# Recurrent branch interleaved with attention, and expert weights stored eight neighbouring rows to a partition

**Trace summary.** One profiled execution on the slowest core, in us unless ns is written; L12 is line 12 of the kernel. 1 busy time (PEld: TensorE's weight loads), 2 busy tenths in 40 slices (PEclk: granted clock), 3 DMA queues, 4 the chain that ended last, 5 costly groups with the idle time before them and its releaser, 6 DMA issues.

```text
span 4632.6 us, 55460 instructions; the slowest of 8 cores (4540.7 to 4632.6 us)
## 1 busy us (share of the span) xinstructions
PE 3132.2 (68%) x17104; PEld 1512.1 (33%) x17104; DVE 1928.5 (42%) x3606; ACT 1620.5 (35%) x2822; POOL 982.3 (21%) x997
## 2 busy tenths in 40 slices
PE   5600333333322699888998989864899898888973
PEld 5300111111101344444444434442444444443431
DVE  2200444444436334333343113484555555444548
ACT  4200444444442345444455321231333333332310
POOL 0100333333320000000000000033444444333433
PEclk8755666666666889999899579977999999999865
DMA  8699993443354999999999021325876888889348
GB/s 284 152 115 109 110 111 72 80 82 72 73 98 59 115 114 114 113 114 114 114 113 114 1 64 44 124 99 164 311 263 245 272 290 284 298 276 276 111 151 312
DMA packets 251564, 698.09 MB, mean 151 GB/s; under 512 B 109008, under 2 KB 113536, under 8 KB 233680
## 3 DMA queue, kind: packets, MB, share of 16 engines
q0 software_dynamic: 155456, 560.87, 61.2%
q1 hardware_dynamic: 93520, 125.29, 8.2%
q10 hardware_dynamic: 2304, 8.39, 0.4%
HBM read 1294.67 MB, written 295.70 MB: 343 GB/s over the span
## 4 chain that ended last, share of the span: by engine, by line
PE 51%; DMA 13%; DVE 11%; issue 7%; another core or an unknown queue 6%; POOL 5%; ACT 5%; SPq 0%; POOLq 0%; DVEq 0%; ACTq 0%
PE pb L1536 11%; PE pb L1561 6%; DMA arena<-wd_scr,arena 6%; PE pb L775 4%; PE pb L751 4%; PE pb L748 3%; PE pb L795 3%; DMA arena<-wu_scr,arena 3%; PE pbt L805 3%; PE pb L1051 2%; PE pbt L820 2%; DVE arena L514 2%; DMA arena<-x_all 2%; POOL arena L564 2%
## 5 line engine op out<-in xcount | busy, mean ns | idle before, releaser
L1536 PE MATMUL pb<-arena 128*128 128x512 bf16 x3072 | 727.8, 392 | 71.0 <-DMA arena<-wu_scr,arena 71.0
L1614 DVE TENSOR_TENSOR arena<-pb,arena 128x512 f32<-128x512 f32 x384 | 245.7, 680 | 632.2 <-PE pb L1536 580.6
L1536 PEld LDWEIGHTS pb<-arena 128*128 128x128 bf16 x3072 | 303.0, 100 | 440.9 <-issue 150.5
L863 ACT ACTIVATE arena<-pb 128x512 bf16<-128x512 f32 (+3 forms) x640 | 343.2, 560 | 270.5 <-PE pb L751 209.4
L1561 PE MATMUL pb<-arena 128*128 128x512 bf16 x1536 | 375.1, 401 | 59.4 <-DMA arena<-wd_scr,arena 52.9
L383 PE MATMUL pb<-arena 128*128 128x512 bf16 x384 | 147.7, 554 | 327.3 <-DVE arena L472 297.0
L1481 POOL DMA_INDIRECT arena<-wu_scr,arena x192 | 189.8, 989 | 417.4 <-PE pbt L1523 319.0
L394 PE MATMUL pb<-arena 128*128 128x512 bf16 x48 | 26.3, 548 | 365.8 <-POOL arena L549 365.8
L775 PE MATMUL pb<-arena 128*128 128x129 bf16 x2368 | 268.3, 240 | 0.0
L748 PE MATMUL pb<-arena 128*128 128x512 bf16 (+3 forms) x642 | 264.4, 412 | 5.6 <-DVE arena L983 5.6
L172 POOL DMA_DIRECT2D wu_scr<-w_up x64 | 46.6, 737 | 966.7 <-DMA wu_scr<-w_up 530.4
(11 more groups left out here) (307 smaller groups left out, 5641.0 us busy)
## 6 DMA issues: line engine op xcount, KB each, us to landing
wu_scr<-w_up POOLq DMA_DIRECT2D x64, 2048.0 KB, 76.7
wd_scr<-w_down POOLq DMA_DIRECT2D x32, 2048.0 KB, 77.3
yall_scr<-arena SPq DMA_DIRECT2D x96, 512.0 KB
arena<-ada_w POOLq DMA_DIRECT2D x12, 2048.0 KB, 15.2
arena<-x_all SPq DMA_DIRECT2D x48, 512.0 KB, 9.7
arena<-win_scr SPq DMA_DIRECT2D x40, 256.0 KB, 37.3
x_scr<-arena SPq DMA_DIRECT2D x16, 512.0 KB, 2.8
arena<-x_scr SPq DMA_DIRECT2D x16, 512.0 KB
```

The source lines that it names most:

```text
L863: e.activation(out=pT[n % 4][:, 0:nq], in_=S[n % 3][:, 0:nq], func=AF.Exp, scale=SCALE).then_inc(*A.tick("exp", n))
L1536: m = e.matmul(UP[h][s][:, :], lhsT=xeT[b][:, half * 4 + k, :], rhs=wup[half][b][:, k, s * D + h * 512:s * D + (h + 1) * 512], start=(half ...
L1614: e.tensor_tensor(out=dst, in0=UP[h][s][:, :], in1=bias[b][:, c0:c0 + 512], op=ALU.add).then_inc(*V.tick("gl"[s] + str(h), u))
```

**Starting point.**

- profiled execution's own time: 4634.24 us
- its span on the slowest core: 4632.6 us (mean granted clock 0.801)
- spans of the eight cores: 4540.7 to 4632.6 us
- busy, share of span: PE 68%, DVE 42%, ACT 35%, POOL 21%
- chain that ended last: PE 51%, DMA 13%, DVE 11%, issue 7%, POOL 5%, ACT 5%

**Task.**

```python
def reference(x, c, positions, ...):           # BATCH 4, SEQ 4096, D 1024
    mod = silu(c) @ ada_w + ada_b
    sh1, sc1, g1, sh2, sc2, g2 = split(mod, 6)
    h = rms_norm(x, norm1_g) * (1.0 + sc1) + sh1
    xr, gr, q, k, v, gl = split(h @ w_in)      # widths 1, 1, 1, 1, 1, 2 x 1024
    y_rnn = recurrent_branch(xr, gr, ...)      # conv of width 4, two 128-wide block
                                               # gates, scan over SEQ, times gelu(gr)
    q = partial_rope(rms_norm(q), positions); k = partial_rope(rms_norm(k), positions)
    y_att = moba_attention(q, k, v)            # 8 heads; own block of 256 and top 3 past blocks
    z = einsum('bsgi,gid->bsgd', stack([y_rnn, y_att]), w_branch)
    x = x + g1 * (sum(sigmoid(gl + b_gate) * z) @ w_out)
    h2 = rms_norm(x, norm2_g) * (1.0 + sc2) + sh2
    return x + g2 * moe_ffn(h2, ...)           # top 4 of 32 experts, clamped SwiGLU
```

**Modification.** The recurrent and table phases are gone as phases. The tables are computed on 128 partitions within norm. The 64 recurrent pieces run inside attention, one started every 11 steps, on one PSUM bank (taken from the three score banks), with two sets of buffers and the stages of a piece spread over 20 steps. Both branches' outputs go to DRAM and are loaded in merge. The casts are issued one per 9 steps, 71 in attention and 25 in merge, eight in flight. A partition's row of cast weights now holds eight neighbouring rows of the expert's matrix, and the transposes of the expert inputs read their source with a stride of eight elements to match.

```diff
+        cast_out = [count("cast_out%d" % i, 16) for i in range(8)]
+
+        MIX0 = 55
+        ATT_CASTS = 71
 ...
-            if j >= 4:
-                e.wait_ge(*cast_out[j % 4].at(j - 4))
+            if j >= 8:
+                e.wait_ge(*cast_out[j % 8].at(j - 8))
             if part < 2:
-                dst, src, n = wu_d[part][rows, :], w_up[x, part * 512:(part + 1) * 512, :], 2 * D
+                dst, src, n = wu_d[part][rows, :], w_up[x].rearrange("(p k) n -> p k n", k=8)[:, part * 4:(part + 1) * 4, :], 2 * D
             else:
-                dst, src, n = wd_d[rows, :], w_down[x], D
-            e.dma_start(out=dst.rearrange("p (k n) -> p k n", n=n), in_=src.rearrange("(k p) n -> p k n", p=128)).then_inc(*cast_out[j % 4].tick(j))
+                dst, src, n = wd_d[rows, :], w_down[x].rearrange("(p k) n -> p k n", k=8), D
+            e.dma_start(out=dst.rearrange("p (k n) -> p k n", n=n), in_=src).then_inc(*cast_out[j % 8].tick(j))
 ...
-        yT = AR.get(BF16, [8, T])
+        off_h = AR.off
 ...
-
-        phases.append(phase_rnn())
 ...
-        phases.append(phase_tables())
 ...
-            S = [pb[0], pb[1], pb[2]]
+            S = [pb[0], pb[1]]
+            R = pb[2][:, :]
 ...
+            RS = 11
+            GC = 1.5957691216057308
+
+            def rnn_at(n, k):
+                r, rest = divmod(n - k + 76, RS)
+                return r if rest == 0 and 0 <= r < 64 else None
+
+            def rnn_own(n, k):
+                r = rnn_at(n, k)
+                return r if r is not None and r % 2 == 1 else None
 ...
+                    if hd == 1:
+                        e.wait_ge(*early_out[0].total())
+                    e.dma_start(out=w, in_=win_b[:, :, c0 + hd * 128:c0 + (hd + 1) * 128]).then_inc(*cnt.tick(hd))
 ...
+                        e.dma_start(out=ya_d[hd][:, g4 * 512:(g4 + 1) * 512], in_=yat[g4 % 2]).then_inc(*ya_out[g4 % 2].tick(hd, g4))
 ...
+                        e.dma_start(out=yr_d[r // 8][:, o * 512:(o + 1) * 512], in_=ys[o % 2]).then_inc(*yr_out[o % 2].tick(r))
 ...
+                def channel_weights(c):
 ...
+                    e.dma_start(out=wx[c % 2], in_=win3[:, :, c * 128:(c + 1) * 128]).then_inc(*wx_in[c % 2].tick(c))
+                    e.dma_start(out=wg[c % 2], in_=win3[:, :, D + c * 128:D + (c + 1) * 128]).then_inc(*wg_in[c % 2].tick(c))
 ...
+                e.dma_start(out=wk, in_=win3[:, :, 3 * D:3 * D + 128]).then_inc(*w0_in[0].tick("w"))
+                e.dma_start(out=wv, in_=win3[:, :, 4 * D:4 * D + 128]).then_inc(*w0_in[1].tick("w"))
+                channel_weights(0)
+                e.dma_start(out=wga, in_=w_rg_a.rearrange("n w v -> w n v")).then_inc(*wrg_in.tick("all"))
+                e.dma_start(out=wgx, in_=w_rg_x.rearrange("n w v -> w n v")).then_inc(*wrg_in.tick("all"))
+                e.dma_start(out=wq, in_=win3[:, :, 2 * D:2 * D + 128]).then_inc(*w0_in[2].tick("w"))
+                channel_weights(1)
+                for g in range(3):
+                    e.dma_start(out=win_d[:, (2 + g) * D:(3 + g) * D], in_=w_in[:, (2 + g) * D:(3 + g) * D]).then_inc(*early_out[0].tick("w"))
+                for n in steps:
+                    if n >= -40 and (n + 40) % 9 == 0:
+                        m = (n + 40) // 9
+                        if m < MIX0:
+                            cast_weights(e, m)
+                        elif m < MIX0 + 5:
+                            i, dst, src = ((1, win_d[:, 5 * D:6 * D], w_in[:, 5 * D:6 * D]), (1, win_d[:, 6 * D:7 * D], w_in[:, 6 * D:7 * D]),
+                                           (2, wbr_d[0:D, :], w_branch[0]), (2, wbr_d[D:2 * D, :], w_branch[1]), (3, wout_d, w_out))[m - MIX0]
+                            e.dma_start(out=dst, in_=src).then_inc(*early_out[i].tick("w"))
+                        else:
+                            cast_weights(e, m - 5)
+                    r = rnn_at(n, 3)
+                    if r is not None:
+                        e.wait_ge(*RV.at("xc3", r))
+                        if r >= 2:
+                            e.wait_ge(*RP.at("i", r - 2))
+                        e.tensor_copy(out=B[r % 2]["xcb"], in_=B[r % 2]["xc"]).then_inc(*RG.tick("xcb", r))
+                        if r % 8 == 0 and 2 <= r // 8 + 1 < 8:
+                            channel_weights(r // 8 + 1)
+                    r = rnn_at(n, 8)
+                    if r is not None:
+                        mm = B[r % 2]["a2"]
 ...
+                    r = rnn_at(n, 11)
+                    if r is not None:
+                        b = B[r % 2]
+                        e.wait_ge(*RA.at("mm", r))
+                        if r % 8 in (0, 1):
+                            e.wait_ge(*RV.at("fix", r))
+                        e.tensor_tensor(out=b["eg"], in0=b["eg"], in1=b["a2"], op=ALU.mult).then_inc(*RG.tick("u1", r))
+                        e.wait_ge(*RG.at("u1", r))
+                        e.tensor_tensor(out=b["eg"], in0=b["eg"], in1=b["xc"], op=ALU.mult).then_inc(*RG.tick("u", r))
+                    r = rnn_own(n, 14)
+                    if r is not None:
+                        gz = B[r % 2]["xc"]
+                        e.wait_ge(*RA.at("gsq", r))
+                        e.tensor_scalar(out=gz, in0=gz, scalar1=0.044715, scalar2=1.0, op0=ALU.mult, op1=ALU.add).then_inc(*RG.tick("gz", r))
 ...
-                    if n >= 3:
-                        e.wait_ge(*A.at("exp", n - 3))
+                    if n >= 2:
+                        e.wait_ge(*A.at("exp", n - 2))
 ...
+                def recurrent(n):
+                    r = rnn_at(n, 0)
+                    if r is not None:
+                        c, j = r // 8, r % 8
+                        if j == 0:
+                            e.wait_ge(*wx_in[c % 2].at(c))
+                        if r:
+                            e.wait_ge(*RA.at("g" if r % 2 == 0 else "eg", r - 1))
+                        for k in range(8):
+                            m = e.matmul(R, lhsT=wx[c % 2][:, k, :], rhs=hT[:, k, j * 512:(j + 1) * 512], start=(k == 0), stop=(k == 7))
+                        m.then_inc(*RP.tick("x", r))
+                    r = rnn_at(n, 4)
+                    if r is not None:
+                        if r == 0:
+                            e.wait_ge(*wrg_in.at("all"))
+                        e.wait_ge(*RV.at("xb", r))
+                        e.wait_ge(*RG.at("xcb", r))
+                        e.matmul(R, lhsT=wga[:, r // 8, :], rhs=B[r % 2]["xcb"], start=True, stop=True).then_inc(*RP.tick("r", r))
+                    r = rnn_at(n, 6)
+                    if r is not None:
+                        e.wait_ge(*RA.at("er", r))
+                        e.matmul(R, lhsT=wgx[:, r // 8, :], rhs=B[r % 2]["xcb"], start=True, stop=True).then_inc(*RP.tick("i", r))
+                    r = rnn_own(n, 8)
+                    if r is not None:
+                        c, j = r // 8, r % 8
+                        if j == 1:
+                            e.wait_ge(*wg_in[c % 2].at(c))
+                        e.wait_ge(*RA.at("eg", r))
+                        for k in range(8):
+                            m = e.matmul(R, lhsT=wg[c % 2][:, k, :], rhs=hT[:, k, j * 512:(j + 1) * 512], start=(k == 0), stop=(k == 7))
+                        m.then_inc(*RP.tick("g", r))
+
                 for n in steps:
-                    if 0 <= n + 2 < N:
-                        scores(n + 2)
-                    if n == -1:
-                        scores(0)
-                        scores(1)
+                    if 0 <= n + 1 < N:
+                        scores(n + 1)
+                    recurrent(n)
 ...
+                def recurrent(n):
+                    r = rnn_at(n, 5)
+                    if r is not None:
+                        er = B[r % 2]["er"]
+                        e.wait_ge(*RP.at("r", r))
 ...
+                        e.activation(out=er, in_=R, func=AF.Exp, scale=-1.0, bias=nba[:, r // 8:r // 8 + 1]).then_inc(*RA.tick("er", r))
 ...
+                    if r is not None:
+                        er = B[r % 2]["er"]
+                        e.wait_ge(*RA.at("er", r))
+                        e.activation(out=er, in_=er, func=AF.Ln, bias=1.0).then_inc(*RA.tick("er2", r))
+                        e.wait_ge(*RA.at("er2", r))
+                        e.activation(out=er, in_=er, func=AF.Exp, scale=-1.0).then_inc(*RA.tick("r", r))
 ...
+                        b = B[r % 2]
 ...
+                        e.activation(out=b["a2"], in_=b["er"], func=AF.Exp, scale=s2[:, r // 8:r // 8 + 1]).then_inc(*RA.tick("a2", r))
 ...
+                        e.activation(out=b["aa"], in_=b["er"], func=AF.Exp, scale=s1[:, r // 8:r // 8 + 1]).then_inc(*RA.tick("aa", r))
+                        e.wait_ge(*RA.at("eg", r))
+                        e.activation(out=b["eg"], in_=b["eg"], func=AF.Ln, bias=1.0).then_inc(*RA.tick("eg2", r))
 ...
+                        e.activation(out=b["eg"], in_=b["eg"], func=AF.Exp, scale=-1.0).then_inc(*RA.tick("ig", r))
```

(127 more changed lines are left out.)

466 lines of the change are left out of this document (145 added, 321 removed).

**Forecast.** TensorE was taken to bound attention, with transfers as second bound. The sum 4634 - 1232 + 260 + 100 + 60 + 15 + 20 + 20 = 3877 us gave a prediction of 3880 us, between 3740 and 4080 us.

**After the run.** The changed kernel's runs took 4348.47 to 4510.83 us (median 4426.62 us), the kernel before beside it 4623.54 to 4849.14 us (median 4697.25 us). The profiled execution took 4346.9 us on its slowest core, where 3877 us had been summed up.

A forecast was written before the change was run, and what follows sets the result against it.

The forecast's parts named there:

- Taking away the recurrent and table phases, -1232 us: Recurrent and table phases: both vanish as stretches of their own, removing 1232 us.
- attention with the recurrent pieces in it at 1620 us: Attention: 896 added matmuls lengthen it by 260 us and stalls by 100 us, to about 1620 us.
- 225 us were forecast: Attention, TensorE: 896 moved matmuls of up to 512 columns at 0.25 us each add 225 us of work.
- 135 us had been allowed: Attention: 225 us of matmuls counted as 260 us with TensorE about 87% busy, plus 100 us for stalls.
- 15 forecast: Norm: computing the tables there costs some 15 us.
- The stride-of-eight transposes, 20 us: Expert transposes: strided reads may load slower; 1536 of them make 120 us now, and 20 us is added.
- The warning on the other side: Attention: the recurrent chain stretches 728 steps from 1.73 to 3.4 us; attention 2500 us, kernel about 4640 us; chance of slower 0.01.
- It waits about 60 us: Experts phase: could start near 2340 us but waits about 60 us for the casts, which end about 2400 us.
- merge pays 20 us for reloading both branches: Merge: reloading both branches' outputs costs 20 us.
- 220 MB at 110 GB/s: Transfers: casts and other weights, about 220 MB, take 2000 us from about 230 us, ending about 2400 us with pacing.
- let route, the phase behind merge, run under the last casts: Merge and route: at 250 and 240 us they let experts start near 2340 us, while casts end about 2400 us.

**Why the prediction was wrong.**

The forecast was 3880 us within 3740 to 4080 us; the kernel took 4348 us. The direction was right, the gain little more than a third of the one forecast (5.9% measured, over 16% expected).

- **Taking away the recurrent and table phases, -1232 us, and attention with the recurrent pieces in it at 1620 us: held, 36 us too low.** Attention took 1658 us, with the recurrent pieces spread over its steps and neither ScalarE (1015 us busy) nor VectorE (834 us) at its limit. TensorE's busy time there rose by 268 us (1361.9 for 1093.7), where 225 us were forecast; its idle time rose by 128 us, the largest part a 100.4 us wait of the gate matmuls for GpSimd's cast of the convolution, where 135 us had been allowed. Norm grew by 17 us (15 forecast).
- **The stride-of-eight transposes, 20 us: smaller than that.** Their weight loads went from 100 to 148 ns, but these overlap other work, and the experts phase took 1283 us for 1277.
- **The warning on the other side, a kernel of 4640 us with attention at 2500:** its sum leaves out 55 us of the forecast's own smaller terms (norm, transposes, merge's reload). It did not come about.
- **"It waits about 60 us" (the experts phase, for the casts), and merge pays 20 us for reloading both branches: the step that failed.** It took the transfers as one sum of bytes, 220 MB at 110 GB/s, under which merge and route would run undisturbed. The bytes and the rate were right: the casts ended near 2420 us, where 2400 us stood in the forecast. But merge did not run under them. The last of the four loads for its first product, issued at 1960 us, came 460 us later, and TensorE stood for 528 us. The experts phase waited for no cast, so the 60 us were not paid there. This step makes 445 of the 470 us between the summed 3877 us and the 4347 us measured.

The main cause of the missing gain is that 25 casts, 470 us of transfers at full share, now lie in merge, whose loads are cut in the smallest pieces, and that these loads cannot pass them. While both queues have work, the DMA engines move one packet of SyncE's loads for each packet of GpSimd's casts, whatever the size of either: 2708 for 2707 packets in 420 us of the changed kernel's merge, 14831 for 14831 in 440 us with the layout part of the change undone. A small packet therefore costs the time of one cast packet, 2.5 us on each engine beside casts in 17 KB packets and 0.47 us beside casts in 3 KB packets. A load of 1024 rows of 256 bytes, 64 packets an engine, takes 3.6 to 3.9 us on a free DMA, 34 to 46 us beside the small cast packets and some 160 us beside the large ones, and more when it stands behind another load. How many casts are in flight does not matter (two for eight: wait 536 us, kernel 4338 us), and neither do the bytes of the loads: beside nearly the same 45 MB of casts they were 0.68, 8.81 or 10.03 MB. The Trainium skill, "DMA: Bandwidth & Descriptors", section "Queues, rings and completion order", states that each DMA engine takes turns between its queues a whole packet at a time. By that rule, the trace agrees: the equal packet counts above are what taking turns gives.

The counts also say what can fit. The 25 casts (52.4 MB) are 189 packets an engine in the changed layout (3024 of them in the run that held them back until merge had ended) and, by their 3.0 KB, an estimated 1090 in the old one, and only as many packets of the loads pass beside them. Merge's loads are 256 an engine before its first product and 2560 in all. Some 65 of them passed in the first 20 us, while the casts were only starting, and the other 191 took all the time of the casts: the first product ran at 2421 us. With the small cast packets merge begins early, but cannot finish before the casts have ended.

The two halves of the change act differently. The interleaving alone gives 4312 to 4327 us, ratio 0.9329. The layout of eight neighbouring rows alone makes the kernel before slower by 16% (5380 us), as the weights of its attention heads then come 297 us after their issue and no longer 63 (medians, with queueing behind one another). Within the changed kernel the layout costs little, some 30 us (4348 to 4372 us against the 4312 to 4327): attention's casts are spread out there, one per 9 steps, a load of head weights lands in 14.7 us at the median, and merge waits for the end of the casts with either layout. It brings nothing either, since a cast of 2 MB takes about 19 us with large packets and 20 with small ones.

That packets are what keeps merge from overlapping is shown by loading the same bytes in merge in longer rows, about a seventh of the packets (384 an engine, 160 of them before the first product). With the casts' small packets the waits in merge fall from 508 to 166 us and the kernel takes 4178 to 4228 us. With the large ones, where about 190 are all that pass, the same loads gain nothing (4364 us). Holding the casts back until merge has ended gains nothing either (4339 us), as their 470 us then stand by themselves.

The forecast also let route, the phase behind merge, run under the last casts. In no run did it. Every phase ends with a drain on each engine, and GpSimd's lasts until its casts in flight have landed: 149 us with eight in flight, 34 us with two. So with few packets in merge, whose last matmul ran at 2284 us, route began only at 2482 us.

**What to carry to other kernels.**

Bulk transfers that fit by the sum of bytes fit beside a phase only if that phase's own loads are few packets: count the packets of the loads that a phase waits for, take the time of one bulk packet as the price of each (here one for one wherever both queues had work), and set the product against how far ahead the loads are asked for. A layout that makes the bulk packets larger is not free: its price is paid by the small loads on the other queue, here 2.5 us for 0.47 us a packet, and it buys nothing where the bulk rate is already the same. And transfers that GpSimd leaves in flight at the end of a phase hold the barrier there, so they overlap nothing beyond it.

**What the runs showed of the hardware.**

- With both queues busy, the 16 DMA engines together moved one packet of SyncE's queue for one of GpSimd's, whatever their sizes: 2708 for 2707 (256 bytes against 17 KB), 14831 for 14831 (against 3 KB), 6384 for 6384 over 1 ms (256 bytes against 17 KB, the layout alone in the kernel before), 2534 for 2533 (rows of 2 and 4 KB against 17 KB).
- The number of casts in flight made no difference to a load on the other queue: 528 us of waiting with eight, 536 us with two. The size of their packets did: 2.5 us for each small packet and engine beside 17 KB packets, 0.47 us beside 3 KB ones.
- A DRAM-to-DRAM cast of 2 MB of output took 18.8 us with 17 KB packets (25 in 470 us, 112 GB/s of output) and 20 us with 3 KB ones (94.13 MB in 880 us, 107 GB/s, with loads beside them).
- GpSimd's drain at the end of a phase lasted until its own casts had landed: 149 to 151 us behind the last issue with eight casts in flight, 34 us with two. SyncE's transfers were waited for by semaphores, so they say nothing here.
- A weight load for a transpose whose source columns lie 16 bytes apart took 148 ns for 98 ns at the median, and its matmul 225 for 219 ns.
